# The first pick's expert index written on its own, and its row gathered first

### Which function is being tuned?

```python
v1, i1 = lax.top_k(s1, PEER_TOPK)          # 16 of 128 keys, highest first
v2, i2 = lax.top_k(s2, PEER_TOPK)
cand = v1[..., :, None] + v2[..., None, :]         # 16 x 16
cidx = i1[..., :, None] * PEER_NKEYS + i2[..., None, :]
top_s, pos = lax.top_k(cand.reshape(...), PEER_TOPK)
eidx = jnp.take_along_axis(cidx.reshape(...), pos, axis=-1)
g = jax.nn.softmax(top_s, axis=-1)
u = expert_down[eidx]
act = jax.nn.gelu(jnp.einsum("chkd,cd->chk", u, xc), approximate=False)
vv = expert_up[eidx]
return jnp.einsum("chk,chkd->cd", g * act, vv)
```

### Which lines change?

After VectorE has the indices of the eight best keys of both sets in round 0, one more instruction writes `first_expert` = first index x 128 + second index. GpSimd gathers pick 0 by it as soon as it is there; from pick 1 on it waits for the first part of the selection, as it did from pick 0. The selection itself still writes all 16 indices.

```diff
+        first_expert = sb("first_expert", [P, 1], u32)
...
             for p in range(WHOLE):
-                if p % EARLY == 0:
+                if p == 0:
+                    pool.wait_ge(first_ready, 1)
+                elif p == 1 or p % EARLY == 0:
                     pool.wait_ge(experts_ready, p // EARLY + 1)
...
                 pool.indirect_dma_start(
                     ring[:, 2 * pair:2 * pair + 2, :].rearrange("p h d -> p (h d)"), None, experts,
-                    bass.IndirectOffsetOnAxis(ap=expert[:, p // TOPK, p % TOPK:p % TOPK + 1], axis=0)
+                    bass.IndirectOffsetOnAxis(
+                        ap=expert[:, p // TOPK, p % TOPK:p % TOPK + 1] if p else first_expert[:, :], axis=0)
                 ).then_inc(gathered[pair], 16)
...
                 for h in range(2):
                     dve.wait_ge(topk_step, first[h])
-                    step(dve.max_index(top1_at[:, h, 0:8], top1[:, h, 0:8], values[:, h, :]))
+                    found = step(dve.max_index(top1_at[:, h, 0:8], top1[:, h, 0:8], values[:, h, :]))
+                if r == 0:
+
+                    dve.wait_ge(topk_step, found)
+                    dve.scalar_tensor_tensor(first_expert[:, :], top1_at[:, 0, 0:1], float(NKEYS), top1_at[:, 1, 0:1],
+                                             ALU.mult, ALU.add).then_inc(first_ready, 1)
```

More of the change, by code:

```diff
@@ L197, in block_kernel @@
         up_landed = [sem(f"up_landed{i}") for i in range(APART)]
-        apart_ready = sem("apart_ready")
+        apart_ready, first_ready = map(sem, ("apart_ready", "first_ready"))
         x_loaded = [sem(f"x_loaded{h}") for h in range(2)]
```

### What does the profiler show before the change?

One profiled execution on the slowest core, in us unless ns is written; L12 is line 12 of the kernel. 1 busy time (PEld: TensorE's weight loads), 2 busy tenths in 40 slices (PEclk: granted clock), 3 DMA queues, 4 the chain that ended last, 5 costly groups with the idle time before them and its releaser, 6 DMA issues.

```text
span 199.1 us, 2127 instructions; the slowest of 8 cores (195.8 to 199.1 us)
## 1 busy us (share of the span) xinstructions
PE 104.3 (52%) x810; PEld 48.4 (24%) x810; DVE 93.2 (47%) x225; ACT 44.6 (22%) x88; POOL 47.2 (24%) x43
## 2 busy tenths in 40 slices
PE   0079999999974747853520155432433423424242
PEld 0059988743431301411200010000000000000011
DVE  1178535001261300592389877465545555454731
ACT  2186444033320401125130311010010010100131
POOL 1003243000000000037750055824255375000000
PEclk9999999999999585597555555555555555555555
DMA  3999999999999999977999999999999999999940
GB/s 57 299 324 328 356 321 326 327 357 322 313 289 337 350 290 311 332 294 223 283 296 334 339 342 339 352 342 339 344 351 344 342 334 344 347 347 318 327 165 26
DMA packets 12881, 61.30 MB, mean 308 GB/s; under 512 B 1572, under 2 KB 1828, under 8 KB 9032
## 3 DMA queue, kind: packets, MB, share of 16 engines
q0 software_dynamic: 4896, 33.56, 49.7%
q1 hardware_dynamic: 7832, 27.60, 42.3%
q10 hardware_dynamic: 144, 0.01, 0.1%
HBM read 61.04 MB, written 0.13 MB: 307 GB/s over the span
## 4 chain that ended last, share of the span: by engine, by line
DMA 48%; PE 25%; DVE 14%; POOL 4%; ACT 3%; issue 3%; SPq 0%; POOLq 0%; DVEq 0%; ACTq 0%
DMA ring<-in_experts,expert 33%; DMA ring<-in_stream 15%; PE psum L633 5%; DVE ring L596 5%; PE psum L648 3%; POOL ring L309 3%; PE psum L707 2%; PE psum L688 2%; PE psum L690 2%; PE psum L689 2%; PE psum L658 1%; PE psum L656 1%; PE psum L657 1%; DVE spread L599 1%; ACT gelu L404 1%
## 5 line engine op out<-in xcount | busy, mean ns | idle before, releaser
L633 PE MATMUL psum<-ring,spread 128*32 128x256 f32 x256 | 34.1, 634 | 64.2 <-DVE spread L599 59.8
L309 POOL DMA_INDIRECT ring<-in_experts,expert x30 | 34.7, 1158 | 89.5 <-DVE expert L570 52.5
L596 DVE SCALAR_TENSOR_TENSOR ring<-ring,x_wide 128x1024 f32<-128x1024 f32 x32 | 39.2, 1224 | 27.6 <-DMA ring<-in_experts,expert 27.2
L633 PEld LDWEIGHTS psum<-ring,spread 128*32 128x32 f32 x256 | 6.8, 142 | 91.4 <-DVE spread L599 84.4
L404 ACT ACTIVATE gelu<-dots,stats 128x1 f32<-128x1 f32 x32 | 9.4, 294 | 73.1 <-DVE ring L596 73.1
L633 PE MATMUL psum<-ring,ffn_T 128*32 128x256 f32 x128 | 13.8, 552 | 7.3 <-DMA ring<-in_stream 6.1
L599 DVE TENSOR_SCALAR spread<-same,gelu,shares 128x32 f32<-128x32 f32 x32 | 11.5, 359 | 12.6 <-ACT gelu L404 11.3
L247 POOL TENSOR_TENSOR lo<-ring,hi 128x1024 fp32r<-128x1024 f32 x3 | 7.2, 2397 | 26.9 <-ACT hi L335 26.9
L648 PE MATMUL psum<-h_T,ring 128*128 128x256 f32 x16 | 6.4, 589 | 11.3 <-DMA ring<-in_stream 11.3
L335 ACT ACTIVATE hi<-ring 128x1024 fp32r<-128x1024 f32 x7 | 7.4, 1058 | 5.6 <-PE psum L658 4.3
L707 PE MATMUL psum<-ring,h_T 128*64 128x512 f32 x32 | 8.0, 607 | 0.0
(11 more groups left out here) (153 smaller groups left out, 138.8 us busy)
## 6 DMA issues: line engine op xcount, KB each, us to landing
ring<-in_stream SPq DMA_DIRECT2D x48, 512.0 KB, 18.4
x_T<-in_all_T SPq DMA_DIRECT2D x2, 512.0 KB, 8.4
squares_keys<-in_keys SPq DMA_DIRECT2D x2, 512.0 KB, 18.0
ring<-in_experts,expert POOLq DMA_INDIRECT x30, 24.1
x_own<-in_residual SPq DMA_DIRECT2D x1, 128.0 KB, 18.3
out_x<-x_att SPq DMA_DIRECT2D x1, 128.0 KB, 1.7
mask<-in_hidden SPq DMA_DIRECT2D x1, 64.0 KB, 11.7
ring<-in_experts,expert_apart POOLq DMA_INDIRECT x4, 26.1
```

Source lines behind the costliest of these rows:

```text
L309: pool.indirect_dma_start(ring[:, 2 * pair:2 * pair + 2, :].rearrange("p h d -> p (h d)"), None, experts, bass.IndirectOffsetOnAxis(ap=exp ...
L596: dve.scalar_tensor_tensor(row, row, 1.0, x_wide[:, :, :].rearrange("p c n -> p (c n)"), ALU.mult, ALU.mult, accum_out=dots[:, p:p + 1]).t ...
L633: done = pe.matmul(target[c * OWN:(c + 1) * OWN, :], left, rows[:, c * QUARTER:(c + 1) * QUARTER], start=start, stop=stop)
```

### How long did it take before?

| what | before |
|---|---|
| median of 3 runs | 201.33 us (201.01 to 202.31) |
| the profiled execution's own time | 201.23 us |
| its span, slowest of 8 cores | 199.1 us (195.8 to 199.1) |
| DMA, mean rate over the span | 308 GB/s, 61.30 MB |
| gathers' queue (software_dynamic) | 33.56 MB, 49.7% of 16 engines' span |
| stream's queue (hardware_dynamic) | 27.60 MB, 42.3% |
| chain of waits, share of the span | DMA 48%, PE 25%, DVE 14%, POOL 4% |
| chain, on the expert gathers alone | 33% |
| VectorE busy | 93.2 us (47%) |
| gathers of whole experts, issue to landing | median 24.1 us, 30 of them |

### What was expected?

The prediction took the kernel to be bound by its DMA engines from 92 us on (0.99 busy at 339 GB/s). Its sum was 201.3 - 2.6 (gap filled) + 0.2 (later picks) = 198.9 us, range 197.9 to 201.1.

### Did it help?

Run time went down by 0.91%.

The changed kernel takes 199.92 us (median of 12 runs, 199.3 to 200.83) against 201.47 us (median of 12 runs) of the kernel before, run beside it. The ratio is 0.9909, 95% interval 0.9883 to 0.9935: 0.9% faster, or 1.5 to 1.8 us. Run once more in a later set, on a chip on which both kernels are slower (202.57 us against 204.28 us before), it gave 0.9910 (0.9878 to 0.9943). The ratios are taken from fast runs alone, so they can differ a little from the quotient of two medians.

A forecast was written before the change was run, and what follows sets the result against it.

The forecast's parts named there:

- the mechanism that was named: From 92 us the kernel is DMA-bound; only bytes moved earlier, into idle DMA time near 88.5 to 92 us, shorten it.
- 2.4 to 2.8 us of the gap are filled, and the time falls by as much: Between 88 and 92 us 951 KB, or 2.8 us, were missed; earlier gathers fill 2.4 to 2.8 us, counted as 2.6.
- Load follows the issue by 4.3 us: First gather, issued at 87.74 us, reaches full load 4.3 us later; issued at 83.0, it carries load from about 87.3.
- The added instruction costs 0.2 us: One small VectorE instruction after the first key indices, about 0.2 us; the later picks come 0.2 us later.
- The stream's end comes up to 3 us later, and the backlog covers that: Input stream ends up to 3 us later; the second selection waits for it, but the backlog of gathers covers that.
- The named way to no gain: VectorE, busy until 91.7 us, holds up the gathers' descriptors; the first gather flows no sooner, giving 201.6 us.

### Why was the prediction right, and where its size was off?

It forecast 198.9 us (197.9 to 201.1), 2.4 us below the 201.3 of before, with faster by over 1% as the likeliest. Measured: 199.92 against 201.47 us, 0.9% faster. The range held, and the time moved by the mechanism that was named, but the gain was two thirds of the forecast and fell within 1%, which had been given 0.32 against 0.64.

**The main cause, shown.** The kernel is bound by its DMA engines from about 92 us to the last gather, and near 90 us they had a gap between the end of the weight stream and the first gathers. The change puts 1 MB into it. Traffic missed from 84 to 96 us went from 1.7 us to none (mean of the cores in one profile of each kernel), and the last dot product begins 1.7 us sooner (188.8 to 187.0 us). With the index still written early but the gather issued as before, the gap was back and the ratio 1.0006. With the gather issued 2.6 us later than in the change, some 60% of the gap was filled and the ratio was 0.9934 against 0.9909.

**"2.4 to 2.8 us of the gap are filled, and the time falls by as much" is the term that was mis-sized.** On the core from which the gap was read the filling came out as forecast: it had missed 2.5 us of traffic and then missed none, and its last dot product began 2.1 us sooner (190.1 to 188.0 us). But that core had the largest gap of the eight (the others 0.4 to 2.2, the mean 1.7), and once it was relieved two others set the end, at 188.8 us. The metric, the slowest core, won 1.4 us in that pair of profiles, and the medians differ by 1.55 us.

**A microsecond of traffic moved forward is not a microsecond won.** In the sets of the experiments, on two chips, the span of every core is on record for every execution. Means over the executions, in us:

| kernel | executions | mean of the cores | slowest core |
|---|---|---|---|
| before, first chip | 23 | 199.8 | 202.0 |
| index early, first gather as before | 10 | 199.8 | 202.0 |
| first gather 2.6 us later than in the change | 5 | 199.1 | 200.6 |
| two gathers early | 7 | 199.7 | 201.1 |
| before, second chip | 17 | 200.0 | 202.3 |
| the change, second chip | 6 | 199.2 | 200.7 |
| before with VectorE held back by 7.3 us, second chip | 12 | 199.9 | 201.8 |

With the change the mean core won 0.8 us (0.5 to 1.0, 95% interval), less than half of the 1.9 us of traffic that the profiles show moved, and the slowest core 1.65 us (1.2 to 2.1): about half of the gain is that the cores end closer together. In part that fits a gap that is largest on the cores that are late: before, the three that issued their first gather last (87.4 to 87.7 us) missed 1.8 to 2.5 us, the two that issued it first (85.6 and 86.2 us) 0.4 and 1.2 us. But the cores also ended somewhat closer together with VectorE held back, where the gap stayed, so the reason is not shown. With two gathers early the mean core won nothing that can be told from 0 (0.1 us, -0.2 to 0.4) and the slowest still 0.85 us. A further 0.3 us of the gain lies outside the slowest core's span (time less span, means: 2.13 us before, 1.86 with the change, and 1.95 with a small early gather that won nothing); no run shows what it is. Why the moved traffic is worth so little on the mean of the cores, and nothing with two gathers early, stays open; the runs show that with the index alone, or with a small early gather in place of the early megabyte, the gain is gone.

**A second loss, which was not foreseen.** The lead in traffic over the kernel before (mean of the cores, at 340 GB/s) was 2.5 us at 104 us and 1.6 us from 136 us on. A second profile of the change, held against the kernel with the index early and the gather as before, on another chip, has a lead of 1.9 us at 120 us and 1.4 us at 136 us. The reason is open. It is not the small number of gathers in the queue: with VectorE held back by 7.3 us in the kernel before, GpSimd issued nothing for 17.6 us on one core (16 to 18 us on the others) and the ratio was 0.9967.

**"Load follows the issue by 4.3 us" held roughly.** The first gather, issued at 83.6 us, has its first packets between 86 and 88 us and over half of the engines' time by 89 us. It shares them with the stream, so its first 0.15 MB take 5.4 us against 3.3 before (means of the cores); the engines are full in that time, so no traffic is lost by it.

**"The added instruction costs 0.2 us" held within the selection, and the time shows none of it.** From the first search of the scores to the eight experts' indices VectorE took 5.58 us before and 5.78 us with the change (from 81.71 to 87.29, and from 82.10 to 87.88 us, each on its slowest core). With that instruction alone the ratio was 1.0006 (0.9979 to 1.0033).

**"The stream's end comes up to 3 us later, and the backlog covers that" was too low, and only in part borne out.** The second round's scores came 4.0 us later (mean of the cores). No idle DMA time followed: the share stayed at 0.97 to 1.00 from 96 us to 185 us. But the lead shrank, as said above, and whether the later scores have a part in that is open. The Trainium skill, "DMA: Bandwidth & Descriptors", section "Queues, rings and completion order", has each DMA engine take turns between the queues it has work for; the trace shows both queues served side by side, 45 packets of the stream's beside 32 of the gathers' from 88 to 89 us. It does not show equal turns behind that: 14 to 18 of the stream's in each microsecond until 92 us beside 33 to 44 of the gathers', and 3 to 15 from there to 99 us. What the tail of the stream waits for in that time no run here shows.

**The named way to no gain did not happen.** It was that VectorE holds up the gathers' descriptors until 91.7 us. In the changed kernel the first gather's packets came by 88 us, with VectorE 90 to 93% busy in each microsecond. A small early gather that could have taken over a start-up for the others won nothing either (ratio 1.0011).

### What carries over to other kernels?

In a kernel bound by DMA, look for the gap between two sources of traffic, and ask which part of the later source's address is known first; moving one transfer into the gap is worth the gap at most: a second early gather gained nothing further and lost about half of the gain (0.9952 against 0.9909). Size the gap on every core, since the slowest one can have the largest, and the next core takes over the end; and look at the mean core's span beside the slowest one's, as here about half of the gain was that the cores ended closer together. What is moved forward pushes the tail of the earlier traffic back (4 us here); whether that was free stayed open.

### What did the runs show of the hardware?

- The first indirect gather of 1 MB issued by GpSimd needed 2.3 to 2.5 us from the start of its issue to its first packets, and 3.3 to 3.5 us to 0.15 MB (means of the cores, read in steps of 0.5 us), in the kernels that left the gap; an earlier small gather did not shorten the latter (3.4 us). With the stream still on the engines the changed kernel needed 4.4 and 5.4 us. The Trainium skill, "DMA: Bandwidth & Descriptors", section "Latency and other measured facts", has about 1 us to the first byte on this path; what was measured here is longer, and it decides.
- DMA engines shown as 0.98 to 1.00 busy moved from 273 to 348 GB/s (means of the cores over 2 to 4 us). So a full share does not mean a full rate: the stretch from 96 to 100 us had 294 GB/s before and 328 with the change, at 0.98 and 0.99.
- Two queues on the same engines can leave the older one's tail far behind: the stream's last unit was waited for until 99.17 us on a core where the first gather's packets began at 86 us.
